# Second norm, last transposes and down gates re-ordered between the output projection and the FFN of an eight-core decoder layer

**Trace summary.** One profiled execution on the slowest core, in us unless ns is written; L12 is line 12 of the kernel. 1 busy time (PEld: TensorE's weight loads), 2 busy tenths in 40 slices (PEclk: granted clock), 3 DMA queues, 4 the chain that ended last, 5 costly groups with the idle time before them and its releaser, 6 DMA issues.

```text
span 1395.2 us, 21505 instructions; the slowest of 8 cores (1386.9 to 1395.2 us)
## 1 busy us (share of the span) xinstructions
PE 1265.6 (91%) x7662; PEld 689.9 (49%) x7662; DVE 712.4 (51%) x1379; ACT 535.5 (38%) x1021; POOL 67.7 (5%) x103
## 2 busy tenths in 40 slices
PE   0678999987889996999999999989999988999998
PEld 0344456655656653666644444444444443444443
DVE  1574232676733345566665423578632464555534
ACT  2473213644522225444433331555411245444202
POOL 1000000000000000000000000000000000000000
PEclk9997999999999999999999999999999998999999
DMA  9967025376593375241454684313617462333602
GB/s 179 243 177 127 1 38 91 49 113 103 96 210 53 70 145 97 40 83 31 84 113 100 170 141 74 61 31 61 152 30 121 79 111 49 72 54 61 106 0 121
DMA packets 35128, 130.38 MB, mean 93 GB/s; under 512 B 2764, under 2 KB 3020, under 8 KB 35024
## 3 DMA queue, kind: packets, MB, share of 16 engines
q0 software_dynamic: 24944, 93.74, 40.5%
q1 hardware_dynamic: 10080, 35.27, 7.8%
HBM read 214.34 MB, written 8.39 MB: 160 GB/s over the span
## 4 chain that ended last, share of the span: by engine, by line
PE 80%; DVE 7%; ACT 5%; DMA 4%; issue 3%; DVEq 0%; POOL 0%; ACTq 0%; SPq 0%; POOLq 0%
PE psum L495 53%; PE psum L1230 10%; PE psum L780 4%; DMA wslot<-w_in 3%; PE psum L1098 3%; PE psum L1310 2%; PE psum L678 2%; ACT sqj L433 1%; DVE C L856 1%; PE psum L471 1%; DVE arena L1100 1%; DVE arena L828 1%; ACT arena L847 1%; PE psum L854 1%; DMA arena<-bada_row 1%
## 5 line engine op out<-in xcount | busy, mean ns | idle before, releaser
L495 PE MATMUL psum<-arena,wslot 128*128 128x512 bf16 (+1 forms) x4640 | 832.0, 340 | 16.6 <-ACT arena L475 7.0
L495 PEld LDWEIGHTS psum<-arena,wslot 128*128 128x128 bf16 x4640 | 453.2, 98 | 378.5 <-issue 37.4
L1230 PE MATMUL psum<-wslot,arena 128*128 128x512 bf16 x704 | 153.4, 379 | 7.2 <-DVE wslot L1182 5.5
L1161 DVE SCALAR_TENSOR_TENSOR arena<-arena,pcol_t 128x1028 f32<-128x1028 f32 (+3 forms) x96 | 115.0, 1198 | 56.0 <-ACT arena L1158 51.0
L1230 PEld LDWEIGHTS psum<-wslot,arena 128*128 128x128 bf16 x704 | 68.3, 98 | 90.9 <-issue 9.9
L1054 ACT ACTIVATE arena<-psum,pcol_t 128x512 bf16<-128x512 f32 (+1 forms) x80 | 47.9, 603 | 162.0 <-PE psum L495 160.9
L433 ACT ACTIVATE sqj<-arena 128x1024 bf16<-128x1024 f32 (+1 forms) x49 | 51.6, 1054 | 151.9 <-DVE arena L1233 101.6
L1163 ACT ACTIVATE arena<-arena 128x1028 f32<-128x1028 f32 (+3 forms) x48 | 47.4, 988 | 126.1 <-DVE arena L1161 126.1
L1148 ACT ACTIVATE arena<-psum 128x512 f32<-128x512 f32 (+1 forms) x110 | 52.4, 512 | 24.7 <-DVE arena L1145 13.1
L1058 DVE TENSOR_TENSOR arena<-psum,arena 128x512 f32<-128x512 f32 (+1 forms) x40 | 23.4, 585 | 73.1 <-PE psum L495 72.1
L1098 PE MATMUL psum<-wslot,arena 128*128 128x512 bf16 (+1 forms) x272 | 60.3, 379 | 0.2
(11 more groups left out here) (176 smaller groups left out, 1075.0 us busy)
## 6 DMA issues: line engine op xcount, KB each, us to landing
wslot<-w_in POOLq DMA_DIRECT2D x32, 1024.0 KB, 11.9
arena<-xin SPq DMA_DIRECT2D x32, 512.0 KB, 15.5
wslot<-w_ada POOLq DMA_DIRECT2D x12, 1024.0 KB, 14.0
wslot<-w_up_a POOLq DMA_DIRECT2D x10, 1024.0 KB, 10.3
wslot<-w_up_g POOLq DMA_DIRECT2D x10, 1024.0 KB, 13.4
wslot<-w_down POOLq DMA_DIRECT2D x8, 1024.0 KB, 9.7
y<-arena SPq DMA_DIRECT2D x16, 512.0 KB, 2.6
xt<-xin SPq DMA_DIRECT2D x15, 512.0 KB, 4.9
```

What stands on the lines that cost most here:

```text
L495: S.op("pe", lambda e: e.matmul(psum[:, b, 0:n], lhsT=wv[:, k, wcol0:wcol0 + 128], rhs=src[:, k, t0:t0 + n], start=(k == 0), stop=(k == 7) ...
L1161: S.op("dve", lambda e: e.scalar_tensor_tensor(out=t3[:, e0:e1], in0=a_s[:, s_ + e0:s_ + e1], scalar=pcol[:, cw + s_:cw + s_ + 1], in1=t3[ ...
L1230: S.op("pe", lambda e: e.matmul(psum[:, b, :], lhsT=act_t[jj][:, t0:t0 + 128], rhs=wv[:, jj % 8, :], start=(jj == 0), stop=(jj == NFF - 1) ...
```

**Timings so far.**

| what | value |
|---|---|
| time, median of 3 runs | 1396.6 us |
| profiled execution: its own time | 1396.78 us |
| profiled execution: span of the slowest core | 1395.2 us |
| spans of the 8 cores | 1386.9 to 1395.2 us |
| granted TensorE clock, by core | 0.974 to 0.979 |
| busy: TensorE matmul | 1265.6 us (91%) |
| busy: VectorE | 712.4 us (51%) |
| busy: ScalarE | 535.5 us (38%) |
| chain that ended last, TensorE's share | 80% |

**Task.**

```python
def rmsnorm(x, g):
    y = x * lax.rsqrt(jnp.mean(x * x, axis=-1, keepdims=True) + EPS)
    return y * g

def conv_ffn(h, w_up, conv_ffn_w, w_down):
    up = h @ w_up                                  # (B,S,2*D_FF), D_FF = 2816
    a, gt = jnp.split(up, 2, axis=-1)
    a = causal_dwconv(a, conv_ffn_w)
    return (jax.nn.silu(a) * gt) @ w_down

# one layer, D_MODEL = 1024
h = rmsnorm(x, g_norm_mix) * (1.0 + sc1) + sh1
x = x + gt1 * mixer(h, ...)                        # ends with z @ w_out
h = rmsnorm(x, g_norm_ffn) * (1.0 + sc2) + sh2
x = x + gt2 * conv_ffn(h, w_up, conv_ffn_w, w_down)
return rmsnorm(x, g_final)
```

**Modification.**

- The second norm is cut in two: the sum of squares and the root (ScalarE) are issued at the end of a chunk as before, the reciprocal and the scaling (VectorE) behind the residual sum of the next chunk's first half. For a stage's last chunk they are issued behind the first half of up block 0.
- The norms of the second stage's tokens, which run during the first stage's down projection, are cut in the same way, so that their last transposes come one job later.
- The taps and the silu of up blocks 0 and 1 are no longer made in two parts. All taps of a block are issued once, behind the last transposes.
- The first two of the three gate multiplications of the first half's down tiles are issued one up unit earlier, ahead of `up_g(19)` and `up_g(20)`; the third ahead of `up_g(21)`, where the second was.

```diff
--- before.py
+++ after.py
@@ -428,21 +428,34 @@
         SH1, SH2 = 0, 24
 
 
-        def rms_rstd(src, r_src, p=128):
+        def rms_root(src, r_src, p=128):
             ssq, r_ssq = stat_col()
             S.op("act", lambda e: e.activation(out=sqj[0:p, :], in_=src, func=AF.Square, accum_out=ssq[0:p]),
                  reads=r_src, writes=[r_sqj, r_ssq])
             sd, r_sd = stat_col()
             S.op("act", lambda e: e.activation(out=sd[0:p], in_=ssq[0:p], func=AF.Sqrt, scale=1.0 / D, bias=EPS),
                  reads=[r_ssq], writes=[r_sd])
+            return sd, r_sd
+
+        def recip(sd, r_sd, p=128):
             rs, r_rs = stat_col()
             S.op("dve", lambda e: e.reciprocal(out=rs[0:p], in_=sd[0:p]), reads=[r_sd], writes=[r_rs])
             return rs[0:p], r_rs
 
-        def norm_to(src, r_src, dst, r_dst, p=128):
-            rs, r_rs = rms_rstd(src, r_src, p)
+        def rms_rstd(src, r_src, p=128):
+            return recip(*rms_root(src, r_src, p), p)
+
+        def norm_parts(src, r_src, dst, r_dst, p=128):
+
+            sd, r_sd = rms_root(src, r_src, p)
+            yield
+            rs, r_rs = recip(sd, r_sd, p)
             S.op("dve", lambda e: e.tensor_scalar(out=dst, in0=src, scalar1=rs, scalar2=None, op0=ALU.mult),
                  reads=list(r_src) + [r_rs], writes=[r_dst])
+
+        def norm_to(*a):
+            for _ in norm_parts(*a):
+                pass
 
         def load_x(row0, p=128, after=()):
             i = state["xt"]
@@ -1099,12 +1112,21 @@
                              reads=[r_z[k][q_] for q_ in tbi(t0, p)] + [r_wslot[si_w[i]]], writes=[r_bank[b]], inc=(k == 7))
                     S.op("dve", lambda e: e.tensor_tensor(out=dst[:, i * 512:(i + 1) * 512], in0=psum[0:p, b, :], in1=dst[:, i * 512:(i + 1) * 512],
                                                           op=ALU.add), reads=[r_bank[b], r_d], writes=[r_d])
+                    if i == 0:
+                        norm_end()
                     yield
                 jx = state["xnb"]
                 state["xnb"] = (jx + 1) % 4
-                norm_to(dst, [r_d], xnb[jx][0:p, :], r_xnb[jx], p)
+                late2.append(norm_parts(dst, [r_d], xnb[jx][0:p, :], r_xnb[jx], p))
+                next(late2[-1])
                 tiles2[g].append((xnb[jx], r_xnb[jx], p))
                 yield
+
+            late2 = []
+
+            def norm_end():
+                while late2:
+                    next(late2.pop(0), None)
 
             def transp2(g):
                 yield from transp_blocks(tiles2[g], hT, chunks[groups[g][0]][0], r_h2[g], G2, r_G2, SH2)
@@ -1139,7 +1161,7 @@
             S.reuse(r_act[16:22] + r_as, r_sg + r_zc + [r_bada] + r_Sm + r_Xs)
             S.reuse(r_tf, r_yc)
 
-            def up_a(j, si, parts):
+            def up_a_lin(j, si, parts):
                 a_s, r_a = as_t[j % 2], r_as[j % 2]
                 if parts[0][0] == T0:
                     S.op("dve", lambda e: e.tensor_copy(out=a_s[:, T0:T0 + 2], in_=ahalo[:, j, :]), reads=[r_ah], writes=[r_a])
@@ -1147,20 +1169,21 @@
                 def ev(b, t0, n):
                     S.op("act", lambda e: e.activation(out=a_s[:, 2 + t0:2 + t0 + n], in_=psum[:, b, 0:n], func=AF.Copy), reads=[r_bank[b]], writes=[r_a])
                 proj(si, (j % 4) * 128, hT, rd_h2, parts, ev, min(4, NFF - j // 4 * 4) * 128)
-                if first and parts[0][0] == T0:
+
+            def up_a_conv(j):
+                a_s, r_a = as_t[j % 2], r_as[j % 2]
+                if first:
                     S.op("dve", lambda e: e.tensor_scalar(out=a_s[:, 2 + T0:2 + T0 + HAL], in0=a_s[:, 2 + T0:2 + T0 + HAL], scalar1=pcol[:, PC_FLAG:PC_FLAG + 1],
                                                           scalar2=None, op0=ALU.mult), reads=[r_a, r_pc], writes=[r_a])
-                e0, e1 = parts[0][0], parts[-1][0] + parts[-1][1]
-                if e1 == NT:
-                    S.op("dve", lambda e: e.tensor_copy(out=ahalo[:, j, :], in_=a_s[:, NT:NT + 2]), reads=[r_a], writes=[r_ah])
+                S.op("dve", lambda e: e.tensor_copy(out=ahalo[:, j, :], in_=a_s[:, NT:NT + 2]), reads=[r_a], writes=[r_ah])
                 t3, r_t = t3f_t[j % 2], r_tf[j % 2]
                 cw = PC_CWF + j * 3
-                S.op("act", lambda e: e.activation(out=t3[:, e0:e1], in_=a_s[:, 2 + e0:2 + e1], func=AF.Identity, scale=pcol[:, cw + 2:cw + 3]),
+                S.op("act", lambda e: e.activation(out=t3[:, T0:NT], in_=a_s[:, 2 + T0:2 + NT], func=AF.Identity, scale=pcol[:, cw + 2:cw + 3]),
                      reads=[r_a, r_pc], writes=[r_t])
                 for s_ in (1, 0):
-                    S.op("dve", lambda e: e.scalar_tensor_tensor(out=t3[:, e0:e1], in0=a_s[:, s_ + e0:s_ + e1], scalar=pcol[:, cw + s_:cw + s_ + 1],
-                                                                 in1=t3[:, e0:e1], op0=ALU.mult, op1=ALU.add), reads=[r_a, r_pc, r_t], writes=[r_t])
-                S.op("act", lambda e: e.activation(out=t3[:, e0:e1], in_=t3[:, e0:e1], func=AF.Silu), reads=[r_t], writes=[r_t])
+                    S.op("dve", lambda e: e.scalar_tensor_tensor(out=t3[:, T0:NT], in0=a_s[:, s_ + T0:s_ + NT], scalar=pcol[:, cw + s_:cw + s_ + 1],
+                                                                 in1=t3[:, T0:NT], op0=ALU.mult, op1=ALU.add), reads=[r_a, r_pc, r_t], writes=[r_t])
+                S.op("act", lambda e: e.activation(out=t3[:, T0:NT], in_=t3[:, T0:NT], func=AF.Silu), reads=[r_t], writes=[r_t])
 
             def up_g(j, si, parts):
                 t3, r_t = t3f_t[j % 2], r_tf[j % 2]
@@ -1194,27 +1217,30 @@
                 if j == 0:
                     drain(out_chunk(2, rest[-1]), *([transp2(1)] if len(rest) == 2 else []))
                     free_w(*si_w)
-                    up_a(0, si_a, head)
-                    up_a(1, si_a, head)
+                    up_a_lin(0, si_a, head)
+                    norm_end()
+                    up_a_lin(1, si_a, head)
                     drain(transp2(2))
-                    up_a(0, si_a, tail)
-                    up_a(1, si_a, tail)
+                    up_a_lin(0, si_a, tail)
+                    up_a_conv(0)
+                    up_a_lin(1, si_a, tail)
+                    up_a_conv(1)
                     continue
                 if j == 1:
                     up_g(0, si_g, tbs)
                     prev = 1
                     continue
-                up_a(j, si_a, tbs)
+                up_a_lin(j, si_a, tbs)
+                up_a_conv(j)
                 if j % 4 == 3 or j == NFF - 1:
                     free_w(si_a)
+                if j >= NFF - 2:
+                    dn_tile(0)
                 up_g(j - 1, gsl[(j - 1) // 4][1], tbs)
                 if (j - 1) % 4 == 3:
                     free_w(gsl[(j - 1) // 4][1])
-                if j == NFF - 1:
-                    dn_tile(0)
             dn_tile(0)
             up_g(NFF - 1, gsl[(NFF - 1) // 4][1], tbs)
-            dn_tile(0)
             free_w(gsl[(NFF - 1) // 4][1])
 
 
@@ -1271,17 +1297,27 @@
             for g in range(3):
                 S.reuse(r_h1[g], olds)
             chunks, _, groups = LAY[1]
-            seq, late = [], []
+            seq, late, held = [], [], []
+
+            def end():
+                while held:
+                    next(held.pop(0), None)
+
             for g in range(3):
                 tiles = []
                 for c in groups[g]:
                     def one(c=c, tiles=tiles):
                         t0, p, row0 = chunks[c]
-                        j = xproc(row0, p)
+                        i = load_x(row0, p)
+                        j = state["xnb"]
+                        state["xnb"] = (j + 1) % 4
                         tiles.append((xnb[j], r_xnb[j], p))
-                    seq.append([one] + late)
+                        held.append(norm_parts(xt[i][0:p, :], [r_xt[i]], xnb[j][0:p, :], r_xnb[j], p))
+                        next(held[-1])
+                    seq.append([end, one] + late)
                     late = []
                 late = [lambda g=g, tiles=tiles: transp(tiles, hT, chunks[groups[g][0]][0], r_h1[g], G1, r_G1, SH1)]
+            seq.append([end])
             seq.append(late)
             return [lambda fs=fs: [f_() for f_ in fs] for fs in seq]
```

**Predicted.** TensorE was taken to bound both stages, waiting for VectorE and ScalarE where the change acts. The terms 16.5 + 2.5 - 1.5 - 4 + 0.5 = 14 us off 1396.6 gave 1382.6 us, range 1375 to 1391 us.

**Effect.** Faster: a run takes 1.1% less time than it did.

The changed kernel takes 1382.7 us (median of 6 runs) against 1396.77 us before; the ratio is 0.9894 with a 95% interval of 0.9881 to 0.9907, so it is 1.1% faster.

A forecast was written before the change was run, and what follows sets the result against it.

The forecast's parts named there:

- The waits in front of the up blocks: Both stages, last transposes, copies behind them and residual sums: of 21.5 us of TensorE waits on the path, 16.5 us go.
- The pace behind the gap: Matmuls behind the gap, at 273 ns against 218 ns in the steady loop: a shorter gap gives back 2.5 us.
- The lag of the products: First stage's loop: late taps make the product's copies lag 5 to 6 us, which stays; 1.5 us lost in banks.
- The gates at the stage's end: Stage's end, two gate multiplications ahead of the products: about 4 us more waiting in the first stage, 0.5 us less in the second.
- The slower time that the prediction names: Both stages: late taps and early gates stall banks and down tiles, some 10 us each, outweighing the gain: about 1399 us.

**Why the prediction was right, and where its terms were not.**

The kernel became 14.1 us faster (1396.8 to 1382.7 us, ratio 0.9894), as forecast, 14 us. The main cause is that the taps and the silu of the first two up blocks no longer stand, on ScalarE, ahead of copies that free PSUM banks for the last transposes and feed the matmuls behind them: moved alone they make the kernel 13.5 us faster (1396.4 to 1382.9 us). The norm cut behind the next chunk's sum alone gives 8.3 us (1388.0 us); both together give 23.5 us (1397.2 to 1373.8 us). Some 9 us of this are lost again by a part that the prediction did not price, the cut of the norms made during the first stage's down projection: with those norms put back in one piece the changed kernel takes 1372.0 us, 24.4 us less than the kernel before. So the gain was priced 10 us too small, a loss of about that size was left out, and that the total came out is luck; the mechanism of the main terms is not.

- **The waits in front of the up blocks** (predicted: 16.5 of 21.5 us go). The mechanism held, the size was low. In the changed kernel the copies behind the last transposes are waited for 0.5 us in all, against 7.0 us, and the waits for residual sums and for the last norm are gone from both transitions. On core 0 the waits in the two transitions were 24.2 us (11.8 and 12.4 us) and are under 1 us, besides a bank wait told of below. Of the 5 us that were left for the last norm and the copies little stayed: with the taps moved alone TensorE waits 0.9 us for the copies and 1.5 us for the last norms, and with the norm cut as well 0.5 us and none.
- **The pace behind the gap** (predicted: 2.5 us back). It held for the second stage, from which it was priced: the matmuls took 273 ns each and now take 222 ns, which over 53 of them is 2.7 us. On core 5 of the kernel before, where these matmuls start at 1157.7 us, the granted clock was 0.50 from 1155 to 1160 us, the lower of its two levels (1.2 GHz), and 0.64 in the next five, behind two waits of 4.4 and 3.3 us; without the waits it stays at the upper level of 2.4 GHz (1.00 on core 2 from 1145 to 1165 us). The Trainium skill ("TensorE: Matmul & The Clock Gate", "HAM oscillation — how this bites in real kernels") says of a matmul kernel that its waits for DMA throttle TensorE, so that the next tile starts cold; the trace agrees for these waits, which are for ScalarE, by 0.50 with them and 1.00 without. The first stage lost pace too, and the prediction has no term for it: on core 5 the clock was 0.50 from 555 to 560 us and 0.72 in the next five, with the projections running again from 558.4 us, and in the changed kernel it is 1.00 from 500 to 560 us. About 4.4 us of matmuls at half the clock make some 2 us more, by an estimate from these rows.
- **The lag of the products** (predicted: 1.5 us in banks in the first stage). It held. The late taps of the first two blocks delay the products, and TensorE waits 1.59 us once for a bank:

```profile
555.64 2.68 DVE L1184 SCALAR_TENSOR_TENSOR arena<-arena,pcol_t 128x1028 f32<-128x1028 f32 x2 [1.07 <-ACT arena L1181]
558.24 1.35 DVE L1192 TENSOR_TENSOR arena<-psum,arena 128x512 bf16<-128x512 f32 x3
...
559.06 16.29 PE L508 MATMUL psum<-arena,wslot 128*128 128x258 bf16 x108 [1.59 <-DVE arena L1192]
```

- **The gates at the stage's end** (predicted: 4 us more waiting in the first stage, 0.5 us less in the second). Direction right, size less: in the first stage the three waits below are 2.11 + 2.30 + 1.04 = 5.5 us, against 1.59 + 0.20 + 1.04 = 2.8 us before, so 2.6 us more on the slowest cores (on core 0 4.1 us against 3.2 us); in the second stage 1.5 us against 2.6 us, 1.1 us less. All three gates move earlier, the first past two products, the others past one each. The gate at 691.45 us, the first, delays the products behind it, and TensorE waits for the bank they hold:

```profile
691.45 2.29 DVE L1205 TENSOR_TENSOR wslot<-wslot,gt2bc 128x4096 bf16<-128x4096 bf16 x1
...
693.65 1.35 DVE L1192 TENSOR_TENSOR arena<-psum,arena 128x512 bf16<-128x512 f32 x3
...
694.49 4.53 PE L508 MATMUL psum<-arena,wslot 128*128 128x258 bf16 x32 [2.11 <-DVE arena L1192]
...
700.61 2.29 DVE L1205 TENSOR_TENSOR wslot<-wslot,gt2bc 128x4096 bf16<-128x4096 bf16 x1
...
703.04 1.89 PE L1256 MATMUL psum<-wslot,arena 128*128 128x512 bf16 x8 [2.30 <-DVE wslot L1205]
...
705.97 10.28 PE L1256 MATMUL psum<-wslot,arena 128*128 128x512 bf16 x45 [1.04 <-DVE wslot L1205]
```

  The cause of the rise is the lag, not the place alone: with taps moved and norm cut but the gates where they were, one wait of 5.4 us for a gate tile stands in the first stage, so the lag costs as much there without the early gates. As a price of the early gates the term has the wrong sign: with the norms during the down projection whole, the eight cores take 867.4 us in the mean from the output projection to the end with the gates where they were, and 864.9 us with them early, so 2.5 us less, by one profiled execution of each. The medians of these two kernels are 1373.8 and 1372.0 us.
- **The step that was missing: the norms during the down projection.** The prediction's sum has no term for them. The stretch from the first stage's first down matmul to the second stage's first gate matmul grew from 85.0 to 95.3 us on core 0 and is 85.8 us with these norms whole; in the mean of the eight cores it is 93.9 us against 86.6 us. The cut helped where the next chunk's sum had stood behind the norm; during the down projection nothing had waited for it. There the cut put a group's last scaling into the same job as the group's transposes, behind a sum and, once, a gate tile (waits of 3.97, 1.76 and 0.27 us on VectorE's scaling, on every core; on core 0 also a granted clock of 0.95 in place of 0.98 over 110 us). Giving the transposes one more job did not help (1381.8 us): the scaling, a job later, also holds one of two input buffers longer, so that the next load and its sum of squares come late and the copies of the transposes stand behind it on ScalarE (8.5 us of waits). That the loss comes from the cut in this place is shown; how it divides between the order in a job and the buffers is shown only in so far as mending the first alone uncovers the second.

The slower time that the prediction names, about 1399 us, does not quite follow from its terms: two losses of 10 us against gains of 16.5 and 2.5 us give 1397.6 us. Nothing else hangs on it.

**What to carry to other kernels.**

Before copies that free PSUM banks, leave nothing in an engine's queue that waits for another engine, if that work is not needed yet; here this was worth 13.5 us of 1396. A reordering that pays in one place is not a pattern to be applied to its likeness elsewhere: ask there which wait it removes, what reads the delayed result next, and which buffer the delayed reader keeps. When a chain between two engines has the same period as the engine it feeds, a lag put into it once stays, and is paid at the next hand-over (here the waits at the first stage's down projection rose from 2.8 to 5.5 us).

**What the runs showed of the hardware.**

Waits of 4.4 and 3.3 us close behind each other, ahead of the second stage's up blocks, came with a granted clock of 0.50 (core 5, 1155 to 1160 us), and with 0.66 over the ten microseconds that hold most of them and the first matmuls behind them (core 2); without the waits the same ten microseconds show 1.00. The shorter waits of the first down stretch, 3.97, 1.76 and 0.27 us on every core, had no such even effect. On core 0 they came with a granted clock of 0.95 in place of 0.98 over 110 us, which is 3.3 us; on core 1 the clock was not lower with them (0.98) than without (0.97). The stretch was 4.4 to 9.9 us longer with them, depending on the core.
